# A hybrid decoder layer on eight cores: the order of gated values, residuals, trailing sums and transposes in the block loop

**Profile.** One profiled execution on the slowest core, in us unless ns is written; L12 is line 12 of the kernel. 1 busy time (PEld: TensorE's weight loads), 2 busy tenths in 40 slices (PEclk: granted clock), 3 DMA queues, 4 the chain that ended last, 5 costly groups with the idle time before them and its releaser, 6 DMA issues.

```text
span 761.4 us, 11944 instructions; the slowest of 8 cores (757.8 to 761.4 us)
## 1 busy us (share of the span) xinstructions
PE 663.8 (87%) x4397; PEld 324.3 (43%) x4464; DVE 498.4 (65%) x461; ACT 321.7 (42%) x420; POOL 205.6 (27%) x202
## 2 busy tenths in 40 slices
PE   0667549977778897999999999999999999999995
PEld 0334325444343444444444444444444444444442
DVE  4999969789796645776776776777777632222222
ACT  5896546443434534445445444444444111111111
POOL 3843200210202032454354343343333110000000
PEclk9987769999879999999999999999999999999999
DMA  8945981492564620364434433113110543333210
GB/s 252 330 107 159 163 258 30 134 220 94 152 159 140 170 83 28 60 107 84 84 56 83 84 56 56 29 29 55 29 28 1 201 146 110 111 110 114 87 73 31
DMA packets 35225, 81.97 MB, mean 108 GB/s; under 512 B 4960, under 2 KB 15056, under 8 KB 35136
## 3 DMA queue, kind: packets, MB, share of 16 engines
q1 hardware_dynamic: 26592, 61.11, 24.8%
q0 software_dynamic: 8576, 20.09, 15.8%
HBM read 79.12 MB, written 22.96 MB: 134 GB/s over the span
## 4 chain that ended last, share of the span: by engine, by line
PE 74%; DVE 12%; issue 5%; DMA 5%; ACT 2%; POOL 1%; SPq 1%; DVEq 0%; ACTq 0%; POOLq 0%
PE ps L775 40%; PE ps L814 21%; PE ps L631 6%; PE ps L560 3%; DMA um<-sb_uJ 2%; DMA sb_x1b<-x 1%; DMA sb_u<-um 1%; PE ps L619 1%; DVE sb_x L1212 1%; DVE sb_hM L1244 1%; DVE sb_pt L1147 1%; PE ps L542 1%; DVE sb_tB L1271 1%; DVE sb_Gp L1155 1%; DVE sb_pt L1187 1%
## 5 line engine op out<-in xcount | busy, mean ns | idle before, releaser
L775 PE MATMUL ps<-sb_h,sb_w_up 128*128 128x512 bf16 x1372 | 312.6, 379 | 6.0 <-DVE sb_cvt L1236 3.8
L1035 ACT ACTIVATE sb_cvt<-ps,sb_vecs 128x1024 f32<-128x1024 f32 (+1 forms) x88 | 106.0, 1204 | 167.1 <-PE ps L777 90.5
L1234 DVE SCALAR_TENSOR_TENSOR sb_cvt<-ps,sb_vecs,sb_cvt 128x1023 f32<-128x1023 f32 (+1 forms) x88 | 112.8, 1282 | 84.2 <-ACT sb_cvt L1035 84.2
L775 PEld LDWEIGHTS ps<-sb_h,sb_w_up 128*128 128x128 bf16 x1408 | 112.7, 97 | 129.3 <-issue 5.0
L1509 POOL TENSOR_TENSOR sb_actT<-sb_cvt 128x1024 bf16<-128x1024 f32 (+1 forms) x44 | 103.5, 2353 | 205.9 <-DVE sb_cvt L1236 186.1
L814 PE MATMUL ps<-sb_w_dn,sb_actT 128*128 128x512 bf16 x689 | 151.2, 379 | 0.9 <-issue 0.2
L1236 DVE SCALAR_TENSOR_TENSOR sb_cvt<-ps,sb_vecs,sb_cvt 128x1022 f32<-128x1022 f32 x88 | 112.8, 1282 | 9.2
L814 PEld LDWEIGHTS ps<-sb_w_dn,sb_actT 128*128 128x128 bf16 x704 | 68.7, 98 | 83.2 <-issue 0.4
L1417 POOL TENSOR_SCALAR sb_stae<-sb_stat 128x1 f32<-128x1 f32 (+2 forms) x43 | 16.5, 383 | 314.0 <-ACT sb_yo L1070 143.0
L1070 ACT ACTIVATE sb_yo<-sb_xd 128x1024 f32<-128x1024 f32 (+1 forms) x17 | 18.0, 1057 | 129.9 <-DVE sb_xd L1403 129.9
L1403 DVE TENSOR_TENSOR sb_xd<-sb_xd,ps 128x1024 f32<-128x1024 f32 (+1 forms) x17 | 20.7, 1220 | 64.5 <-PE ps L814 64.5
(11 more groups left out here) (218 smaller groups left out, 605.5 us busy)
## 6 DMA issues: line engine op xcount, KB each, us to landing
sb_x<-x SPq DMA_DIRECT2D x22, 512.0 KB, 9.7
sb_w_up<-w_up POOLq DMA_DIRECT2D x22, 512.0 KB, 6.4
x<-sb_x SPq DMA_DIRECT2D x16, 512.0 KB, 3.5
sb_xd<-x SPq DMA_DIRECT2D x16, 512.0 KB, 4.0
y<-sb_yo SPq DMA_DIRECT2D x16, 512.0 KB, 2.9
sb_w_dn<-w_down POOLq DMA_DIRECT2D x22, 256.0 KB, 7.8
sb_stg<-w_in SPq DMA_DIRECT2D x8, 512.0 KB, 13.9
sb_x1b<-x SPq DMA_DIRECT2D x6, 512.0 KB, 8.5
```

The costliest lines, as they stand in the source:

```text
L775: ins = e.matmul(o[:, i * 512:(i + 1) * 512], lhsT=w, rhs=h2[2 * u + i][:, k, 0:512], start=(k == 0), stop=(k == 7))
L1035: e.activation(out=cvt[:, n % 2, gv, 0:1024 - c0], in_=bank(2 * pair(h), 2)[:, c0:1024], func=AF.Identity, scale=cw(ch, 2), bias=cb(ch)).t ...
L1234: STT(out=c1, in0=p1, scalar=cw(ch, 1), in1=c1, op0=ALU.mult, op1=ALU.add).then_inc(o.up(s_v))
```

**Timings so far.**

| | us |
|---|---|
| median of 3 runs | 762.6 (762.15 to 762.78) |
| profiled execution, its own time | 762.51 |
| its span, slowest core (all: 757.8 to 761.4) | 761.4 |
| TensorE matmul busy | 663.8 (87%) |
| VectorE busy | 498.4 (65%) |
| ScalarE busy | 321.7 (42%) |
| GpSimd busy | 205.6 (27%) |
| granted TensorE clock, mean of the slowest core | 0.955 |
| chain that ended last: TensorE, VectorE, issue, DMA | 74%, 12%, 5%, 5% |

**Reference program.**

```python
def _s5_mixer(u, ...):
    bu = jnp.einsum('gph,nlgh->nlgp', b_bar, uf)               # 32 groups x 64 complex states
    _, h = lax.associative_scan(_lin_rec_op, (a_seq, bu), axis=1)
    y = jnp.real(jnp.einsum('ghp,nlgp->nlgh', c, h)) + d_skip * uf
    y = jax.nn.gelu(y, approximate=False)
    return y * jax.nn.sigmoid(y @ w_glu)

def _pool_mixer(v, ...):                                       # trailing means over 2, 4, 8, 16 tokens
    pooled = means - seq
    return einsum('nlgc,gcd->nlgd', pooled, w_pool) * pool_scale

def _layer(x, ...):
    proj = _rmsnorm(x, norm_mix_g) @ w_in                      # 1024 -> 512 (u) + 512 (v)
    x = x + concat([y_s5, y_pool]) @ w_out                     # the residual
    h = _rmsnorm(x, norm_ffn_g)
    hup = h @ w_up                                             # 1024 -> 2 x 2816
    gate, val = causal_depthwise_conv3(hup)
    return x + (gelu(gate) * val) @ w_down
```

**Modification.** VectorE forms the gated values of block b - 1 ahead of the two scans of block b (passes 2 and 3; in pass 1 they stay behind the scans). The first two residuals of block b - 1 stand ahead of the pool branch's trailing sums of block b + 1, where the sums stood ahead of them (in pass 1, ahead of the second). In the last pass the transposes of block 1 for the second norm stand ahead of the gate projection of block 2, on TensorE, on ScalarE and in the ring. Two waits name their semaphore outright, since the last counted operation is another one now.

```diff
--- before.py
+++ after.py
@@ -312,13 +312,15 @@
     for b in range(1, NBLK):
         if b < last:
             turns_in(b + 1, range(4))
+        if b == last:
+            turns_tr2(b - 2)
         turns_four("gl", b - 1, s_mix)
         if b < last:
             turns_in(b + 1, range(4, 8))
         if b == 1:
             turn(("tr1", "s"), s_te1, SAMP1 + 1)
             turn(("i", "s"), s_sie, 2)
-        if b >= 2:
+        if 2 <= b < last:
             turns_tr2(b - 2)
         if b + 2 <= last:
             turns_tr1(b + 2, (0, 1))
@@ -686,11 +688,13 @@
             chunk_states(b)
             if b < last:
                 in_proj(b + 1, range(4))
+            if b == last:
+                norm2_tr(b - 2)
             gate_proj(b - 1)
             within_chunks(b)
             if b < last:
                 in_proj(b + 1, range(4, 8))
-            if b >= 2:
+            if 2 <= b < last:
                 norm2_tr(b - 2)
             if b == 1:
 
@@ -980,6 +984,9 @@
                 square1(n3 + 1)
             if b < last:
                 evac_in(b + 1, range(4))
+            if b == last:
+                for t in range(4):
+                    evac_tr2(b - 2, t)
             tanh_gate(b - 1)
             if b + 2 <= last:
                 square1(n3 + 2)
@@ -1265,7 +1272,9 @@
             if b > 0:
                 TT(out=tA[:, :, 0], in0=cm1[:, 0], in1=cm2[:, 1], op=ALU.subtract).then_inc(o.up(s_v))
                 TT(out=tC[:, :, 0], in0=cm2[:, 0], in1=cm1[:, 1], op=ALU.add).then_inc(o.up(s_v))
-            e.wait_ge(*o.last)
+            if b >= 2:
+                gated(b - 1)
+            e.wait_ge(s_v, o.n[s_v])
             if b == 0:
                 e.wait_ge(s_rd, 1)
             e.tensor_tensor_scan(out=fl(tB[:]), data0=fl(rdec[:]), data1=fl(tA[:]), initial=0.0, op0=ALU.mult, op1=ALU.add).then_inc(o.up(s_scan))
@@ -1274,8 +1283,9 @@
             if b > 0:
                 e.wait_ge(s_y2, 2 * b)
                 e.tensor_copy(out=Hb[:, :, :, 0], in_=HL[:]).then_inc(o.up(s_v))
-                gated(b - 1)
-            e.wait_ge(*o.last)
+            if b == 1:
+                gated(0)
+            e.wait_ge(s_scan, o.n[s_scan])
 
             TT(out=C1, in0=B1, in1=tabc[:], op=ALU.mult).then_inc(o.up(s_v))
             TT(out=D1, in0=A1, in1=tabs[:], op=ALU.mult).then_inc(o.up(s_v))
@@ -1308,12 +1318,10 @@
                 e.wait_ge(*o.last)
                 TT(out=hn[:, 0], in0=m1[:, 0], in1=m2[:, 1], op=ALU.subtract).then_inc(o.up(s_v))
                 TT(out=hn[:, 1], in0=m1[:, 1], in1=m2[:, 0], op=ALU.add).then_inc(o.up(s_v))
-                xadd(b - 1, 0)
+            xadd(b - 1, 0)
+            xadd(b - 1, 1)
             if b < last:
                 pool_sums(b + 1)
-            if b > 1:
-                xadd(b - 1, 0)
-            xadd(b - 1, 1)
             normed2(b - 1, 0)
             xadd(b - 1, 2)
             if b == 1:
```

**Outcome.** Slower: a run takes 0.95% more time than it did.

| | before | after |
|---|---|---|
| median, us | 762.69 (762.15 to 763.57, 4 runs) | 769.68 (769.50 to 771.38, 4 runs) |
| ratio | 1 | 1.0095, 95% interval 1.0079 to 1.0111 |
| cores of the profiled execution, us | 757.8 to 761.4, mean 760.0 | 761.8 to 770.3, mean 765.4 |

The change makes the kernel 7.0 us slower. Two things happened: all cores are later, by 5.4 us on the mean of the profiled executions, and they lie 8.5 us apart where they lay 3.6 us apart. The second difference is smaller over all executions: 6.9 to 8.5 us, mean 7.4, in the four of the kernel after, and 3.2 to 7.4 us, mean 4.8, in 25 later ones of the kernel before.

A forecast was written before the change was run, and what follows sets the result against it. The prediction took VectorE and TensorE to bound the loop in turns, and TensorE alone behind it. Its terms, 3.4 - 3.4 + 1.0 + 1.5 = +2.5 us, taken as 2.2, gave 764.8 us, 8 in 10 between 761.0 and 768.0.

The forecast's parts named there:

- Pass 1 delays the start of pass 2 by 3.4 us: Pass 1: VectorE waits for tile 1 ahead of the sums, tile 3's banks come free late; pass 2 starts +3.4 us.
- low-clock term: Pass 3, tile 2: after about 6 us idle TensorE is expected to run at a low clock, costing 1.5 us.
- Pass 2 gives about 3.4 back: Pass 2: TensorE's 4.88 us wait and slow matmuls go, VectorE's wait for tile 3 disappears; about 3.4 us comes back.
- pass 3 would start near where it did: Start of pass 3: +3.4 us from pass 1 and -3.4 us from pass 2 leave it near its present place.
- Pass 3 loses 2.5 us: Pass 3: 1.0 us of waiting for the gate projection and 1.5 us for the low clock at tile 2.
- the late y round trip: Pass 3: residual 2's store delays the y transfers, the gate projection starts some 2 us later, gated values wait 1 us.
- The slowest core sets the time: Pass 3: the forecast had one figure for the early gated values' wait for the gate projection, 1 us.
- The way to the other side: Waits ahead of pass 2 absorb pass 1's delay, pass 2 keeps 2 to 3 us: 760.2 us; faster by over 0.2%: 15%.

**Why the prediction was wrong.**

The forecast was 764.8 us, between 761.0 and 768.0, slower as the likeliest side. The direction was right; the loss is 7.0 us, three times what was forecast.

**Main cause: pass 1 of the loop.** There the change puts residual 1 ahead of the trailing sums. VectorE then waits 4.0 us for the output projection of tile 1, does the 6.3 us of sums afterwards, and frees the banks for tile 3 late; TensorE waits 5.2 us and comes back at the low clock. Pass 2 starts 6.6 us later on the mean of the cores (165.1 against 158.5 us). With this one order put back and all the rest of the change kept, the kernel took 764.4 us, 0.10% over the kernel before and not 0.95%. Pass 3 is the second cause: with it alone put back the kernel took 766.4 us, 0.31% over.

**Step by step** (times are means of the cores' profiled executions unless said otherwise).

- *Pass 1 delays the start of pass 2 by 3.4 us.* This is the step that failed, by its size: it measured 6.6. The mechanism was right. From tile 1 to tile 3 the forecast had 13.5 us; it took 14.4 on the slowest core, and on the mean tile 3 fell 4.3 us further behind tile 0 than before, 0.9 over the forecast. Of the 14.4 us 0.6 passed between the end of residual 2 and the start of tile 3, which the forecast put at nothing. The larger part of the miss is a term that was left out: behind its wait tile 3 took 6.1 us on the mean, 4.2 before, another 1.9 (the granted clock on the slowest core was 0.57 there); the last 0.4 was there before pass 1's tiles began. The forecast gave pass 3 a low-clock term for just such a pause and gave pass 1 none. One row misled it: on the core whose trace it was read from, tile 3 took 5.09 us before, so it was slow already; five of the eight cores had 3.61, and three had 5.0 to 5.3 with no long pause ahead.
- *Pass 2 gives about 3.4 back.* It gave 3.6: TensorE's wait of 4.9 us behind the gated values and the slow matmuls after it went. The figure owes something to luck: it was pass 1's loss given back, by VectorE's wait for tile 3, and that wait was 2.2 us. What went were the waits for tiles 1 and 2 as well (on core 6 1.4, 0.9 and 2.2 us for tiles 1, 2 and 3 before, 0.7 us in all after). And that pass 3 would start near where it did fell with pass 1: it starts 3.0 us later.
- *Pass 3 loses 2.5 us, 1.0 for the late y round trip and 1.5 for the low clock.* The mechanism was right. On the mean it lost 3.3: 1.1 up to tile 2, and 2.2 at tile 2, which took 5.8 us behind a pause of up to 6.3 us, 3.6 before. With the gated values and the transposes of pass 3 alone put back it took 39.2 us again, as before the change. That the store of residual 2 holds the y transfers back was right as well: with the store issued behind them the kernel took 767.9 us and no core's gated values waited.
- *The slowest core sets the time.* The forecast took VectorE's wait for the gate projection in pass 3 as one number, 1.0 us, which the mean (0.9) bears out. But the gated values start 1.7 to 3.1 us late on three cores and not late at all on the other five, and those three were the last to end. The cores reached the feed-forward part 7.3 us apart, 3.8 before, and the latest of them 9.0 us later than the latest before.
- *The way to the other side*, that waits ahead of pass 2 absorb pass 1's delay, did not happen: from the start of tile 3 to pass 2 it took 12.7 us before and 14.6 after, longer by just what tile 3 itself took longer.

**Why a large gain showed so little.** The change does remove a wait of nearly 5 us in pass 2, and with pass 1 alone put back pass 3 starts at 203.7 us, 3.4 us earlier than in the kernel before. Pass 3 gives this away, because VectorE's list is the longer one there: early gated values make TensorE early with two tiles and then leave it standing 6.3 us until the recurrences are done, at the low clock when it returns. The two moves also need each other in pass 2: both together make it 3.6 us shorter, the residuals' order alone 3.4 us longer (the kernel took 774.7 us), gated values and transposes alone 1.1 us longer (767.6 us).

What stays open: why the gate projection of pass 3, which waits for the y round trip, starts 9.6 us apart on the cores, 5.2 before; and whether pass 2's new order alone, gated values and residuals, with passes 1 and 3 left as they were, would be faster than the kernel before. That kernel was not run. An estimate from the starts above: pass 3 would begin at 203.7 us and take 39.2, so the up projection would start at 242.9 us on the mean and not at 246.3, 3.4 us earlier.

**What to carry to other kernels.**

Before an operation that waits for another engine is moved ahead of a long one that doesn't, ask in each pass whether its input is there: residual 1's was 0.7 us away in pass 2 and 4 us in pass 1, and the sums had been hiding that. Add the clock's price to every new TensorE pause (behind pauses of 3.4 to 6.3 us a tile took 4.5 to 6.6 us in these kernels, 3.6 at the full clock), and read such prices from several cores, not from the slowest alone. A result that comes over a DMA round trip and is put at the head of an in-order engine's list hands the transfer's spread to the slowest core.

**What was unexpected of the hardware.**

The cores run the same program, and how far they drift apart depends on its order. In the kernel before, pass 3 takes 39.2 to 39.3 us from its start to the first up projection on every one of the eight cores. In the changed kernel, where VectorE's list waits for the y transfers, it takes 40.2 to 45.5 us. With the store of residual 2 behind those transfers it takes 40.3 to 41.7 us, and with the gated values behind the scans again 39.0 to 39.8 us, although the gate projection starts 9.1 us apart on the cores there: the scans take up the transfer's spread. The metric sees it, since the slowest core counts. The kernel with pass 1 put back has its first up projection 0.6 us earlier than before on the mean of the cores and 1.2 us later on the latest, and its time is 0.10% longer.

Not all of the distance between cores comes from there. With the residuals' order alone changed pass 3 takes 39.2 to 39.7 us and the up projection still starts 6.9 us apart, because the cores entered pass 3 already 6.3 us apart. These are single profiled executions.
